# A decoder layer with a 16-expert MoE: the stores of the scaled rows and the loads of the last norm's weights are issued at other points of the DMA queue

### What is the reference?

```python
x = layer_norm(ALPHA * x + mix, ln1_g, ln1_b)            # (512, 1024) float32
comb = route(x, w_router, router_bias)                   # top 2 of 16 experts per token
out = zeros
for e in range(16):
    h = silu(x @ w_gate[e]) * (x @ w_up[e])              # w_gate, w_up: 1024 x 512
    out = out + comb[:, e:e + 1] * (h @ w_down[e])       # w_down: 512 x 1024
x = layer_norm(ALPHA * x + out, ln2_g, ln2_b)
```

### What does the change do?

The four stores of the scaled rows (2 MB) and the two loads of the last norm's weights (1 MB) stood between the loads of up weights for expert 1 and for expert 2. Now the stores stand right behind the load of gate weights for expert 2, and the norm's weights behind the last weight load of all. ScalarE's wait for the stores moves from expert 0's result to expert 1's, which is the one written over the scaled rows. GpSimd's wait for the stores, ahead of its first scatter, is unchanged.

```diff
@@ SyncE
             sp.dma_start(up_w[1].rearrange("p c n -> p (c n)"), w_up_v[1]).then_inc(up_in[1], 16)
 
-            for t in range(NT):
-                sp.dma_start(acc_rows_v[t], x_sb[:, t, :]).then_inc(acc_out, 16)
-            sp.dma_start(ln_gb[:, 0, :], ln2_g.broadcast_to([P, D])).then_inc(ln2_in, 16)
-            sp.dma_start(ln_gb[:, 1, :], ln2_b.broadcast_to([P, D])).then_inc(ln2_in, 16)
 
             def expert(e, i, b, ahead):
                 if ahead >= 2:
                     sp.wait_ge(u_low_used, e + 1)
...
                 if ahead == 4:
                     sp.wait_ge(g_full, 1)
                     sp.dma_start(gate_w[0].rearrange("p c n -> p (c n)"), w_gate_v[2]).then_inc(gate_in[0], 16)
+                    for t in range(NT):
+                        sp.dma_start(acc_rows_v[t], x_sb[:, t, :]).then_inc(acc_out, 16)
...
+            sp.dma_start(ln_gb[:, 0, :], ln2_g.broadcast_to([P, D])).then_inc(ln2_in, 16)
+            sp.dma_start(ln_gb[:, 1, :], ln2_b.broadcast_to([P, D])).then_inc(ln2_in, 16)
             sp.wait_ge(y_out, 16 * (E - 1))
@@ ScalarE
                 if ahead >= 1:
-                    if ahead == 4:
+                    if isinstance(e, int) and e == 1:
                         act.wait_ge(acc_out, 16 * NT)
                     act.wait_ge(y_full, e + 1)
```

### What does the profiler show before the change?

The page is one execution under the profiler, slowest core; times in us unless marked ns, Lnnn a source line. Parts: engine busy times, 40 slices in busy tenths (PEclk is TensorE's granted clock), DMA queues, the critical chain, the costliest instruction groups (busy, mean ns, idle before and its releaser), DMA issues.

```text
span 561.2 us, 7470 instructions
## 1 busy us (share of the span) xinstructions
PE 517.7 (92%) x2634; PEld 380.4 (68%) x2634; DVE 408.0 (73%) x669; ACT 339.6 (61%) x507; POOL 79.2 (14%) x62
## 2 busy tenths in 40 slices
PE   4999999999999999589989999999999999999940
PEld 3667777877577888577657777777777777777620
DVE  3434535446654486697499999999999999998775
ACT  4423434425325226655488877797778887788772
POOL 1000000660000000012132212121112212111110
PEclk9999999999999999689999999999999999999985
DMA  9832221370006942659999999999999999999472
GB/s 286 253 75 76 75 76 47 98 306 1 1 1 236 411 180 76 224 185 375 377 398 359 360 383 364 372 391 391 390 373 376 392 389 387 359 400 389 121 255 94
DMA packets 39604, 144.54 MB, mean 258 GB/s; under 512 B 8310, under 2 KB 18678, under 8 KB 35480
## 3 DMA queue, kind: packets, MB, share of 16 engines
q1 hardware_dynamic: 35880, 131.34, 61.1%
q0 software_dynamic: 3696, 12.84, 9.3%
HBM read 131.33 MB, written 12.98 MB: 257 GB/s over the span
## 4 chain that ended last, share of the span: by engine, by line
PE 77%; DMA 10%; DVE 6%; ACT 3%; issue 2%; SPq 1%; POOL 0%; POOLq 0%; DVEq 0%; ACTq 0%
PE bank L968 9%; PE bank L707 5%; PE bank L960 5%; PE bank L712 5%; PE bank L708 5%; PE bank L956 5%; PE bank L1002 5%; PE bank L957 5%; PE bank L974 5%; PE bank L1048 4%; PE bank L1049 4%; DMA wbuf<-in_w_gate_dram 4%; DMA wbuf<-in_w_up_dram 3%; PE bank L764 2%; PE bank L855 2%; PE bank L940 2%
## 5 line engine op out<-in xcount | busy, mean ns | idle before, releaser
L1374 DVE TENSOR_TENSOR low_w<-wbuf,up_H 128x1024 fp32r<-128x1024 f32 x64 | 74.2, 1215 | 5.7 <-ACT up_H L1809 5.6
L1458 DVE TENSOR_TENSOR low_w<-wbuf,gate_H 128x1024 fp32r<-128x1024 f32 x64 | 74.1, 1219 | 4.4 <-ACT gate_H L1809 4.4
L1482 DVE TENSOR_TENSOR low_w<-wbuf,down_H 128x1024 fp32r<-128x1024 f32 x64 | 75.2, 1215 | 1.4 <-ACT down_H L1877 1.4
L1809 ACT CAST up_H<-wbuf 128x1024 fp32r<-128x1024 f32 x64 | 62.4, 1049 | 13.9 <-DMA wbuf<-in_w_up_dram 13.9
L1809 ACT CAST gate_H<-wbuf 128x1024 fp32r<-128x1024 f32 x64 | 62.5, 1060 | 4.4 <-DMA wbuf<-in_w_gate_dram 4.4
L2003 POOL DMA_INDIRECT v_region<-x_rows,small x16 | 33.9, 2121 | 207.5 <-DVE small L1436 178.6
L1877 ACT CAST down_H<-wbuf 128x1024 fp32r<-128x1024 f32 x64 | 62.4, 1057 | 0.2 <-DMA wbuf<-in_w_down_dram 0.2
L707 PE MATMUL bank<-xT_H,in_H 128*128 128x512 f32 x128 | 52.9, 413 | 0.0
L956 PE MATMUL bank<-gate_H,xH 128*96 128x512 f32 x128 | 51.3, 400 | 1.3 <-ACT gate_H L1809 1.3
L1048 PE MATMUL bank<-up_H,xH 128*96 128x512 f32 x128 | 50.5, 395 | 0.0
L957 PE MATMUL bank<-gate_H,xL 128*96 128x512 f32 x128 | 50.4, 394 | 0.0
(11 more groups left out here) (207 smaller groups left out, 983.9 us busy)
## 6 DMA issues: line engine op xcount, KB each, us to landing
wbuf<-in_w_gate_dram SPq DMA_DIRECT2D x16, 2048.0 KB, 19.6
wbuf<-in_w_up_dram SPq DMA_DIRECT2D x16, 2048.0 KB, 23.0
wbuf<-in_w_down_dram SPq DMA_DIRECT2D x16, 2048.0 KB, 21.5
wbuf<-in_w_in_dram SPq DMA_DIRECT2D x10, 1024.0 KB, 6.1
x_sb<-in_x_dram SPq DMA_DIRECT2D x8, 512.0 KB, 5.2
wbuf<-in_w_o_dram SPq DMA_DIRECT2D x1, 4096.0 KB, 16.2
x_rows<-wbuf SPq DMA_DIRECT2D x4, 512.0 KB, 3.3
acc_rows<-x_sb SPq DMA_DIRECT2D x4, 512.0 KB, 11.1
```

The costliest lines, as they stand in the source:

```text
L1374: nc.vector.tensor_tensor(up_L[b][:, c, :], up_w[b][:, c, :], up_H[:, c, :].bitcast(F32), ALU.subtract).then_inc(up_low, 1)
L1458: nc.vector.tensor_tensor(gate_L[b][:, c, :], gate_w[b][:, c, :], gate_H[:, c, :].bitcast(F32), ALU.subtract).then_inc(gate_low, 1)
L1482: nc.vector.tensor_tensor(down_L[b][:, c, :], down_w[b][:, c, :], down_H[c].bitcast(F32), ALU.subtract).then_inc(down_low, 1)
L1809: nc.scalar.copy(high[:, c, :], w[:, c, :]).then_inc(high_ready, 1)
```

### How long did it take before?

| what | value |
|---|---|
| median of 3 runs | 562.45 us (561.46 to 567.29) |
| the profiled execution | 563.04 us, span 561.2 us |
| TensorE busy | 517.7 us, 92% |
| VectorE busy | 408.0 us, 73% |
| ScalarE busy | 339.6 us, 61% |
| DMA over the span | 144.54 MB, mean 258 GB/s |
| DMA, slices from about 253 us to 519 us (14 us each) | 359 to 400 GB/s |
| one load of gate weights | 2048.0 KB, median 19.6 us from issue to landing |
| one load of up weights | 2048.0 KB, median 23.0 us |
| one store of scaled rows, four in all | 512.0 KB, median 11.1 us |
| weights of the last norm, two loads | 512.0 KB each |

### What did the forecast say?

From about 253 us the DMA engines, at some 380 GB/s, and TensorE were both taken to be at their limit. 562.45 - 3.0 (early gap) + 0.2 (late backlog) = about 559.6 us, range 558.2 to 562.0.

### Faster or slower?

About level: a run takes 0.48% less time than it did.

| | kernel before | changed kernel |
|---|---|---|
| median of 20 runs | 563.39 us (561.46 to 567.29) | 560.87 us (558.29 to 562.46) |
| ratio to before | | 0.9952, 95% interval 0.9937 to 0.9966 |
| span of the profiled execution | 561.2 us | 559.1 us |

The gain is 0.48%, some 2.7 us by the ratio; the two medians differ by 2.5 us. Over 20 runs the kernel before came out 0.94 us above the median of three runs from which the prediction started.

The account below looks back on a forecast made before the run.

Parts of the forecast that it names:

- the early wait ends: Expert 2's gate load lands near 269.5 us, before ScalarE is free at 273.1; its wait and TensorE's 3.0 us go.
- Only at the start does a transfer hold the chain: From about 253 us, only expert 2's late gate load delays the chain, costing TensorE 3.01 us between 273 and 295 us.
- nearly balanced: Late expert stage: TensorE 3.0 us earlier against 2.7 us of queue relief from the norm's 1 MB; 0.2 us allowed.
- the way to the other side: Late up loads land no earlier, ScalarE's waits grow 3 us each, TensorE stalls in the last experts: 563.5 us; no own chance.
- the deferred transfers disturb nobody: Stores drain around 273 to 277 us, GpSimd's first scatter may slip harmlessly; norm's weights load after 520, wanted near 547 us.

### Why the prediction's number was right and one of its steps was not

The prediction said 559.6 us (558.2 to 562.0), 2.8 us below the median of the kernel before that it started from, 562.45; measured were 560.87 us against 563.39, a ratio of 0.9952, some 2.7 us. From the later median of before, the same 2.8 us would have given 560.6.

**The main cause of the gain.** From about 250 to 520 us the kernel stands at two limits at once: TensorE, 17.9 us per expert, and the DMA engines, which at some 385 GB/s are slightly too slow for the 7.08 million bytes per expert (that would take 395), so that the backlog grows until loads land too late for the last experts. In the kernel before, TensorE also stood still for 3.01 us between 273 and 295 us, because ScalarE waited for expert 2's gate weights. The change takes 1 MB, the norm's weights, out of this stage, which shortens the DMA engines' work by 2.7 us; so the early gap can close and the time is not lost again at the end. With the norm's weights moved alone the kernel took 561.19 us (0.9958, interval 0.9939 to 0.9976); with the stores moved alone it took 562.4 us (0.9993, interval 0.9967 to 1.002). The two intervals touch, but the traces part them: TensorE had no late gap with the former and 2.39 us of late gaps with the latter. Of the two moves, only that of the norm's weights shows a gain.

**Right: the early wait ends.** It was forecast that expert 2's gate load would land before ScalarE wants it, and that TensorE's gap of 3.0 us would go. In the changed kernel ScalarE starts at 274.24 us without a wait, and TensorE is busy for 22.00 of 22.00 us between 273 and 295 us. The landing was forecast at 269.5 us, 8 us earlier, for 3.1 million bytes at 380 GB/s; it came at 267.7 us (issued at 256.30, 11.4 us to landing). The norm's 1 MB was worth what its bytes are: with it alone out of the way ScalarE's wait ended at 274.69 instead of 277.48 us, 2.79 us earlier. The stores were worth more than theirs: with them alone moved the load landed at 269.4 us, 8.0 us earlier, where 2.1 million bytes at 380 GB/s are 5.5. Why is open. It did not matter for the time, as ScalarE is free for the load only from 273 us on.

**Wrong in weight: "Only at the start does a transfer hold the chain".** That is how the trace of the kernel before looks, and the prediction took from it the 3.0 us of the early gap as the gain, to be had by moving 3 MB from ahead of one load. It also saw that TensorE would then come 3.0 us earlier to late loads which 1 MB less brings forward by only 2.7 us, called this nearly balanced, and took off 0.2 us. What it missed is that this balance decides the whole gain and is not a correction to it: a gap closed early is kept only if the loads at the end of the stage can come earlier too. With the stores moved alone the early gap was closed just as well, and TensorE stood still for 2.39 us between 400 and 520 us, where it had been busy for 120.00 of 120.00 us in the profile before. With the norm's loads put behind the moved stores, the early gap was closed too (22.00 of 22.00 us from 273 to 295), and the ratio was 0.9995 (late gaps of 3.36 us, in the slowest of its 12 runs). So the late backlog is a second bound of equal weight. The prediction's number holds because the two terms, 3.0 us of gap and 2.7 us of DMA time, are nearly equal here; that the smaller of the two is what the change gains is concluded from these runs and was not varied.

**Half right: the way to the other side.** The prediction's rival had late up loads that come no earlier, and TensorE stalling in the last experts. This is what happens as soon as the 1 MB stays in the stage; its 563.5 us was close to the 562.4 us with the stores moved alone and the 562.84 us with the norm's loads behind the moved stores. In the change itself it does not happen, or only just: one of two profiles shows a late gap of 1.17 us.

**Right: the deferred transfers disturb nobody.** It was forecast that GpSimd's first scatter might start some us late and that the norm's weights would be in time. In the first profile of the changed kernel the scatter waited for the stores and started at 275.10 instead of 273.31 us, and TensorE had no gap from it. The norm's weights were issued at 505.47 us, behind the last weights, had landed by 524.7 us and are first used at 535.0.

The Trainium skill, "DMA: Bandwidth & Descriptors", section "Queues, rings and completion order", says that on each DMA engine the descriptors of a ring are consumed in ring order. By it, a load waits for the bytes issued ahead of it on the same queue; the trace agrees, by the 2.79 us for 1 MB. The same page, section "Where 436 GB/s comes from", states a ceiling of 435 GB/s for the 16 ports; this kernel's mix of loads, gathers and scatters with addition stayed below that, with 373 GB/s from 295 to 400 us and 386 from 400 to 520 us in the kernel before, at a DMA share of 1.02, and for the question here the measured rate is the one that decides.

**What stays open.** No kernel was tried that takes the 1 MB out and keeps the early gap, so that the early gap must go too is concluded only from the profile before, in which TensorE had no other gap in the stage. The profile before was also not the commonest case. Its mean TensorE clock is 0.972, the median of 35 runs of the same kernel 0.968. Between 245 and 260 us it has the full clock, while the two profiles of the changed kernel have 0.83 and 0.85, and ScalarE reaches expert 2's gate weights up to 1.8 us later in those. In such runs of the kernel before, the early gap was probably smaller than 3.0 us; its size there was not measured.

### What carries over to other kernels?

Where TensorE and the DMA engines are both without a pause in a stage, closing a gap at its start gains only what the DMA engines can follow: count the bytes per step against the rate that the trace shows, and see whether the time from issue to landing grows from step to step (here 21.3, 22.8, 26.2 us). Then bytes that need not travel in this stage are worth about their full DMA time (2.4 us measured for 1 MB moved out, 5.7 us for 2 MB put in, each within some 1.5 us), and a reordering within it gained nothing clear of the noise (0.4 us with the stores moved alone, 0.3 us with the norm's loads behind them). Look at the last waits of the stage before crediting the first one.

### What did the runs show of the hardware?

- A DMA share of 1.02 did not tell whether the queue keeps up. From 400 to 520 us, the kernels before and after and the one with the norm's weights moved alone show it with TensorE fully busy, the one with 2 MB of stores more with 6.00 us of gaps in 120; the rate is 380 to 386 GB/s in all four.
- TensorE's granted clock in one and the same stretch, 245 to 260 us, varied between profiles: 1.00 before; 0.83 and 0.85 in two profiles of the changed kernel; 0.85 with the norm's loads behind the moved stores; 0.89 with the stores or the norm's weights moved alone, and with 2 MB of stores more; 1.00 with two stores sent early. The clock moves between its levels of 1.2 and 2.4 GHz (0.50 and 1.00) there: in the first profile of the changed kernel it was 0.50 from 245 to 249 us and 1.00 from 251 us. TensorE had been busy only 11.4 to 12.3 of the 20 us before that stretch. The profiles differ before any moved transfer is issued (from 225 to 245 us 0.66 in the kernel before, 0.61 and 0.60 in the changed one, 0.74 with the stores moved alone), so the change is not the reason.
- The clock can also fall behind a late gap: 0.59 and 0.56 from 505 to 509 us in the slowest run with the norm's loads behind the moved stores, after TensorE had been busy for 2.31 of 4.00 us; that expert took some 1.6 us longer. With 2 MB of stores more there was a gap of 2.49 us before 505.67 us, and the clock from 504 to 510 us stayed at 1.00, so not every such gap costs this.
